# Hybrid gMLP and Mamba-2 block on eight cores: two programs by core parity, with 17 and 15 output chunks in place of 16 and 16

## What was changed

A class `Half` holds the schedule, and two are built. The even cores run no prefix and four main passes of 4, 4, 4 and 5 chunks. The odd cores run four prefix passes of 4, 4, 4 and 5 chunks and four main passes of 4, 4, 4 and 3. Each engine branches on the core's parity at the start. The flag and its multiplications go. Buffers grow from 512 to 640 positions; to make room the weight ring has 7 slots in place of 8, the convolution accumulators are 3 in place of 4, the residual tiles have 5 places of their own in place of 8 (`xt` goes, later ones land where the next pass's x was), and `xrs` and `acT` live in `gmx`. A pass of 5 chunks takes each weight block in two segments of 384 and 256 positions.

```diff
-NSLOT = 8
-NXT = 3
-NRS = 8
+W = 640
+NSLOT = 7
+NRS = 5
 NCV = 3
-NCA = 4
+NCA = 3
...
+        for p, c in enumerate(self.nc):
+            if p == self.np and p:
+                b += 1.0
+            self.start.append(b)
+            b += (176.0 if self.main(p) else 24.0) * c / 4
...
+    def segs(self, p):
+        return {3: [(0, 3)], 4: [(0, 4)], 5: [(0, 3), (3, 2)]}[self.nc[p]]
...
+    def project(self, pl, f, t, p, n, i):
+        for s in range(self.ls(p) + 1):
+            pl.put(t + 0.6 * f * s, "pj", p, n, i, s)
+            pl.put(t + (1.05 if s == self.ls(p) else 0.65) * f, "ev", p, n, i, s)
...
+HALVES = (Half((), (4, 4, 4, 5)), Half((4, 4, 4, 5), (4, 4, 4, 3)))
...
-    nc = bass.Bass("TRN2", target_bir_lowering=False)
+    nc = bass.Bass("TRN2", target_bir_lowering=False, dynamic_dma_scratch_size=4096)
...
-                    _, p, n, i = u
-                    wv = weights_here((p, n, i)).rearrange("p (k c) -> p k c", k=16)
+                    _, p, n, i, s = u
+                    lo, hi = h.seg(p, s)
+                    if s == 0:
+                        weights_here((p, n, i))
+                    wv = wview(h, (p, n, i)).rearrange("p (k c) -> p k c", k=16)
...
-                        m = e.matmul(pb(b), lhsT=wv[:, kc, :], rhs=rhs[kc], start=(kc == 0), stop=(kc == 15))
-                    m.then_inc(*on("pj", p, n, i))
+                        m = e.matmul(pb(b, 0, hi - lo), lhsT=wv[:, kc, :], rhs=rhs[kc][:, lo:hi],
+                                     start=(kc == 0), stop=(kc == 15))
+                    m.then_inc(*on("pj", p, n, i, s))
...
-                elif k == "fH":
-                    e.wait_ge(*at("Hn", 3, 7, 0))
-                    e.tensor_scalar(out=H[:].rearrange("p g n -> p (g n)"), in0=H[:].rearrange("p g n -> p (g n)"),
-                                    scalar1=cols[:, C_FLAG:C_FLAG + 1], scalar2=None, op0=ALU.mult).then_inc(*on("Hflag"))
...
+        def by_half(e, program):
+            with e.If(e.partition_id() % 2):
+                sg.half = 1
+                program(e, HALVES[1])
+            with e.Else():
+                sg.half = 0
+                program(e, HALVES[0])
```

More of the change, by code:

```diff
@@ L76, in order @@
         return [u for _, _, u in sorted(self.items)]
[L79 to L107, removed]
@@ L110, in plan_norm @@
[L110 to L216, removed]
@@ L219, in make_schedule @@
[L219 to L239, removed]
@@ L242 @@
[L242 to L261, removed]
@@ L325, with __init__, main, early @@
-BANK, BANK_FREE = bank_plan()
+class Half:
+    def __init__(self, prefix, main):
+        self.nc = list(prefix) + list(main)
+        self.np = len(prefix)
+        self.last = len(self.nc) - 1
+        self.start = []
+        b = 0.0
+        for p, c in enumerate(self.nc):
[3 more added lines that the diff above has]
+            b += (176.0 if self.main(p) else 24.0) * c / 4
+        self.xcol = [16 * 128 * sum(self.nc[:p]) for p in range(len(self.nc))]
+        self.ocol = [16 * 128 * sum(self.nc[self.np:p]) for p in range(len(self.nc))]
+        self.make_schedule()
+        self.convs = [u[1:4] for u in self.sched if u[0] == "tp"]
+        self.conv_at = {v: i for i, v in enumerate(self.convs)}
+        self.weights = []
+        for u in self.sched:
+            if u[0] == "pj" and u[4] == 0:
+                self.weights.append((u[1], u[2], u[3]))
+            elif u[0] == "vv" and u[3] == 0:
+                self.weights += [(u[1], "v", 4 * u[2] + q) for q in range(4)]
+        self.w_at = {w: i for i, w in enumerate(self.weights)}
+        self.bank_plan()
+    def main(self, p):
+        return p >= self.np
+    def early(self, p):
+        return p > self.np
+    def n(self, p):
+        return 128 * self.nc[p]
+    def segs(self, p):
+        return {3: [(0, 3)], 4: [(0, 4)], 5: [(0, 3), (3, 2)]}[self.nc[p]]
+    def seg(self, p, s):
+        c0, m = self.segs(p)[s]
+        return 128 * c0, 128 * (c0 + m)
+    def ls(self, p):
+        return len(self.segs(p)) - 1
+    def pairs(self, p):
+        return [(c, min(2, self.nc[p] - c)) for c in range(0, self.nc[p], 2)]
+    def lq(self, p):
+        return len(self.pairs(p)) - 1
+    def back2(self, p, g):
+        return (p, g - 2) if g >= 2 else (p - 1, 6 + g)
+    def back1(self, p, g):
+        return (p, g - 1) if g else (p - 1, 7)
+    def project(self, pl, f, t, p, n, i):
+        for s in range(self.ls(p) + 1):
+            pl.put(t + 0.6 * f * s, "pj", p, n, i, s)
+            pl.put(t + (1.05 if s == self.ls(p) else 0.65) * f, "ev", p, n, i, s)
+    def conv_block(self, pl, f, t, p, n, i, silu):
+        self.project(pl, f, t, p, n, i)
+        pl.put(t + 1.3 * f, "tp", p, n, i)
+        pl.put(silu, "si", p, n, i)
+    def plan_prefix(self, pl, p):
+        b, f = self.start[p], self.nc[p] / 4
+        def at(x):
+            return b + f * x
+        for g in range(8):
+            t = 3 * g
+            for j in range(2):
+                self.conv_block(pl, f, at(t + j), p, "x", 2 * g + j, at(t + j + 2.3))
+            self.conv_block(pl, f, at(t + 2), p, "B", g, at(t + 4.3))
+            for q in range(self.lq(p) + 1):
+                x = t + 5.5 + q * (1.0 if self.nc[p] == 4 else 0.7)
+                pl.put(at(x), "tr", p, g, q)
+                pl.put(at(x + 0.2), "tv", p, g, q)
+            pl.put(at(t + 8.3), "st", p, g, 0)
+            pl.put(at(t + 8.5), "hc", p, g, 0)
+        pl.put(at(0.6), "da", p)
+        pl.put(at(0.8), "dt", p)
+        pl.put(at(2.6), "db", p)
+        pl.put(at(2.8), "dw", p)
+        pl.put(at(4.2), "dx", p)
+        pl.put(at(5.9), "de", p)
+        if p == self.np - 1:
+            pl.put(at(2.0), "hk")
+        self.plan_norm(pl, p + 1, at(0.2), 0.75 * f, at(14.0), 0.55 * f)
+    def plan_norm(self, pl, p, t_sq, step_sq, t_sc, step_sc):
+        for k in range(16):
+            pl.put(t_sq + k * step_sq, "sq", p, k)
+            if self.early(p):
+                pl.put(t_sq + 0.6 + k * step_sq, "na", "x", p, k)
+            if not self.early(p) or k == 15:
+                pl.put(t_sq + 1.2 + k * step_sq, "nx", p, k)
+            pl.put(t_sc + k * step_sc, "sc", p, k)
+        pl.put(t_sq + 1.3 + 15 * step_sq, "rs", p)
+    def plan_main(self, pl, p):
+        b, f, nc, ls = self.start[p], self.nc[p] / 4, self.nc[p], self.ls(p)
+        def at(x):
+            return b + f * x
+        for j in range(4):
+            for c in range(nc):
+                t = at(11 * j + 7) + c
+                pl.put(t, "vv", p, j, c)
+                pl.put(t + 1.05, "v1", p, j, c)
+        pl.put(at(44.2), "nv", p)
+        fill = [11 * g + 3 for g in range(4)] + [11 * g + x for g in range(4, 8) for x in (3, 5, 7, 9, 10)]
+        fill += [88 + x for x in range(8)]
+        for cb in range(16):
+            tz, tu = fill[2 * cb], fill[2 * cb + 1]
+            tm = tu if cb >= 2 else 45.9 + cb
+            self.project(pl, f, at(tz), p, "gz", cb)
+            self.project(pl, f, at(tu) + 0.001, p, "gu", cb)
+            for s in range(ls + 1):
+                pl.put(at(tm + 0.9) + 0.01 * s, "mx", p, cb, s)
+                pl.put(at(tm + 1.1) + 0.01 * s, "mk", p, cb, s)
+        for g in range(8):
+            t = 11 * g
+            self.conv_block(pl, f, at(t + 0), p, "x", 2 * g, at(t + 3.6))
+            self.conv_block(pl, f, at(t + 1), p, "x", 2 * g + 1, at(t + 3.7))
+            self.conv_block(pl, f, at(t + 2), p, "B", g, at(t + 4.2))
+            self.conv_block(pl, f, at(t + 4), p, "C", g, at(t + 6.2))
+            if p == self.np and p:
+                pl.put(at(t + 3.95), "ch", p, g)
+                pl.put(at(t + 4.6), "cx", p, g)
+            for j, place in enumerate((5, 6) if g < 4 else (6, 8)):
+                self.project(pl, f, at(t + place), p, "z", 2 * g + j)
+            step = 1.2 if nc <= 4 else 0.9
+            for q, (c0, m) in enumerate(self.pairs(p)):
+                pl.put(at(t + 6.2 + step * q), "tr", p, g, q)
+                pl.put(at(t + 6.4 + step * q), "tv", p, g, q)
+                pl.put(at(t + 8.3 + (step + 0.4) * q), "st", p, g, q)
+                for c in range(m):
+                    pl.put(at(t + 8.5 + (step + 0.4) * q + 0.1 * c), "hc", p, g, c0 + c)
+            for c, x in enumerate((7.4, 8.8, 9.0, 10.4) if nc <= 4 else (7.4, 8.6, 8.8, 10.0, 10.2)):
+                pl.put(at(t + x), "hb", p, g, c)
+            for s in range(ls + 1):
+                pl.put(at(t + 7.9 + 0.1 * s), "cb", p, g, s)
+                pl.put(at(t + 9.0 + 0.1 * s), "cm", p, g, s)
+            pl.put(at(t + 2.8) if g or self.early(p) else at(t + 6.0), "br", p, g)
+            pl.put(at(t + 7.6), "ee", p, g)
+            for hl in range(4):
+                pl.put(at(t + 8.3 + 0.7 * hl), "re", p, g, hl)
+            pl.put(at(t + 11.4), "ex", p, g)
+            for s in range(ls + 1):
+                pl.put(at(t + 13.2 + s), "yf", p, g, s)
+                pl.put(at(t + 13.4 + s), "yt", p, g, s)
```

(266 more changed lines are left out.)

913 lines of the change are left out of this document (455 added, 458 removed).

## The computation

```python
def reference(x, ...):
    h = rms_norm(x, norm_w[l])
    proj = h @ w_in[l]                               # (b, s, 18464)
    u, v, z_a = proj[..., :o1], proj[..., o1:o2], proj[..., o2:o3]
    z_b, xbc, dt_raw = proj[..., o3:o4], proj[..., o4:o5], proj[..., o5:o6]
    gate_logits = proj[..., o6:].reshape(b, s, 2, D_MODEL)
    y_a = gmlp_spatial_gating(u, v, z_a, ...)        # 128-position chunks
    y_b = ssd_branch(z_b, xbc, dt_raw, ...)          # conv, then the scan below, 32 heads, 8 groups
    branch_d = jnp.einsum('bsne,ned->bsnd', jnp.stack([y_a, y_b], axis=2), w_branch[l])
    merged = jnp.sum(jax.nn.sigmoid(gate_logits + b_gate[l]) * branch_d, axis=2)
    x = x + merged @ w_out[l]
    return rms_norm(x, final_norm_w)

def step(h, inp):                                    # per chunk, in order
    st, dec = inp
    return h * dec[..., None, None] + st, h          # the state that enters each chunk
```

## Where the time went without the edit

| what | before |
|---|---|
| median of 3 runs | 3143.8 us (3142.32 to 3145.1) |
| profiled execution, span of its slowest core (core 2) | 3157.9 us |
| span of the eight cores in it | 3116.1 to 3157.9 us |
| PE busy | 3012.0 us, 95% of the span |
| PE matmuls against `sb_hT` (input projections) | 1770.9 us |
| PE matmuls against `sb_ybuf`, `sb_vm` | 450.3 and 393.1 us |
| DVE, ACT, POOL busy | 52%, 45%, 14% |
| weight loads `sb_ring<-wn` | 800 of 512 KB, 79.2% of the 16 DMA engines' span |
| HBM read | 924.24 MB, 298 GB/s over the span |

### Profiler output for the unedited kernel

One profiled execution on the slowest core, in us unless ns is written; L12 is line 12 of the kernel. 1 busy time (PEld: TensorE's weight loads), 2 busy tenths in 40 slices (PEclk: granted clock), 3 DMA queues, 4 the chain that ended last, 5 costly groups with the idle time before them and its releaser, 6 DMA issues.

```text
span 3157.9 us, 49486 instructions; the slowest of 8 cores (3116.1 to 3157.9 us)
## 1 busy us (share of the span) xinstructions
PE 3012.0 (95%) x15646; PEld 1432.6 (45%) x15950; DVE 1639.9 (52%) x2590; ACT 1406.1 (45%) x2819; POOL 441.3 (14%) x828
## 2 busy tenths in 40 slices
PE   6999999999999989999999989999999899999997
PEld 2444444444444444444444434444444344444443
DVE  3887885666521346766221556764214556662114
ACT  5577655667411136566220356664111455761011
POOL 2111111111111111111111111111111111111111
PEclk9999999999999999999999999999999888999998
...
GB/s 198 194 148 158 176 127 128 168 152 158 161 184 182 179 173 173 163 173 153 175 184 169 190 160 165 179 161 155 188 179 182 169 145 140 168 166 148 159 172 150
DMA packets 157836, 524.96 MB, mean 166 GB/s; under 512 B 17680, under 2 KB 17936, under 8 KB 153488
## 3 DMA queue, kind: packets, MB, share of 16 engines
q0 software_dynamic: 115344, 419.61, 79.2%
...
HBM read 924.24 MB, written 17.04 MB: 298 GB/s over the span
## 4 chain that ended last, share of the span: by engine, by line
PE 61%; DVE 14%; ACT 9%; issue 8%; DMA 7%; SPq 1%; DVEq 1%; ACTq 0%; POOL 0%; POOLq 0%
PE ps L646 55%; DVE sb_cacc L1155 5%; PE ps L664 3%; DMA sb_ring<-wn 2%; DMA out<-sb_yac 2%; DMA sb_ybuf<-x_all 2%; ACT sb_dec L979 2%; ACT sb_e L969 1%; DVE sb_scT L1234 1%; ACT sb_cacc L878 1%; ACT L969 1%; ACT sb_dec L985 1%; DMA sb_dec<-acd 1%; SPq L506 1%; DVE sb_hT L1043 1%
## 5 line engine op out<-in xcount | busy, mean ns | idle before, releaser
L646 PE MATMUL ps<-sb_hT,sb_ring 128*128 128x512 bf16 x7745 | 1770.9, 383 | 26.5 <-ACT sb_gz L890 8.8
L646 PEld LDWEIGHTS ps<-sb_hT,sb_ring 128*128 128x128 bf16 x7936 | 773.3, 98 | 935.9 <-issue 87.8
L558 POOL DMA_DIRECT2D sb_ring<-wn x800 | 425.0, 533 | 2671.3 <-PE ps L646 2276.8
L1155 DVE SCALAR_TENSOR_TENSOR sb_cacc<-sb_xpre,sb_cols,sb_cacc 128x512 f32<-128x512 f32 x672 | 503.0, 750 | 261.0 <-ACT sb_cacc L878 212.5
L646 PE MATMUL ps<-sb_ybuf,sb_ring 128*128 128x512 bf16 x2010 | 450.3, 379 | 2.0
L1132 DVE TENSOR_TENSOR sb_dec<-sb_dec,ps 128x512 f32<-128x512 f32 x128 | 88.0, 687 | 596.9 <-PE ps L646 596.9
L646 PE MATMUL ps<-sb_vm,sb_ring 128*128 128x512 bf16 x1753 | 393.1, 380 | 2.3
L895 ACT ACTIVATE sb_dec<-ps,sb_cols 128x512 f32<-128x512 f32 x128 | 87.9, 687 | 689.1 <-PE ps L646 689.0
L646 PEld LDWEIGHTS ps<-sb_ybuf,sb_ring 128*128 128x128 bf16 x2048 | 200.1, 98 | 241.9
L646 PEld LDWEIGHTS ps<-sb_vm,sb_ring 128*128 128x128 bf16 x1792 | 174.3, 98 | 205.8 <-issue 2.3
L664 PE MATMUL ps<-sb_ring,sb_hT 128*128 128x512 bf16 x996 | 253.4, 407 | 12.0 <-DMA sb_ring<-wn 8.2
...
## 6 DMA issues: line engine op xcount, KB each, us to landing
sb_ring<-wn POOLq DMA_DIRECT2D x800, 512.0 KB, 8.8
...
```

Source lines behind the costliest of these rows:

```text
L558: e.dma_start(out=ring[:, i % NSLOT, :], in_=wn[block_of(name, n)]).then_inc(*on("w%d" % (i % NSLOT), WEIGHTS[i], by=16))
L646: m = e.matmul(pb(b), lhsT=wv[:, kc, :], rhs=rhs[kc], start=(kc == 0), stop=(kc == 15))
L1155: e.scalar_tensor_tensor(out=cacc[:, m % NCA, :], in0=xpre[:, m % NCV, t:t + 512], scalar=cols[:, C_CW + 32 * t + ci:C_CW + 32 * t + ci + ...
```

## Measured

The kernel now needs 3.1% more time.

The changed kernel is slower: 1.0308 times the time before, 95% interval [1.0287, 1.0328].

What follows compares the result with a forecast made beforehand. TensorE was taken to bound the main passes, with DMA nearly as full. Odd cores' 139 us less gave 3005 us; 10 to 20 us lost in the last pass and a few us of small items made 3020, range 2990 to 3070.

Steps and rivals of the forecast that it cites:

- A main pass of four chunks keeps its length, 664 us: Odd cores' full main passes: each was taken at 664 us, as read from x tile loads in the kernel before.
- The even cores end early, the odd ones gain a quarter of a prefix pass and lose a quarter of a main pass: 139 us less, 3005 us: Whole kernel: odd cores set the end, gaining at most 27 us of prefix and losing 166 us of main pass.
- the small items: Seven slots, two segments in the last prefix pass and short instructions' fixed costs add a few us; lost flags return a few.
- The three-chunk pass runs into the DMA rate of 191 GB/s: Odd cores' last main pass: 498 us would want 204 GB/s; at 191 it takes 534 us; 10 to 20 us loss expected.
- the 508 to 518 expected: Length in us of the odd cores' last main pass: 498 us plus an expected loss of 10 to 20 us.
- Seven slots cost a few us: Weight ring: seven slots, counted with segments and short instructions, were to take a few us more in all.
- the way to the slow side that I had named: Odd cores' main passes: weight waits of 25 us in each of three, short pass loses 100: 3180 us; slower given 0.03.

## Looking back

### Why the prediction was wrong

The main cause: **the wider decay rows cut one broadcast from runs of 8 KB into runs of 2 KB, and beside the stream of weight loads it then lands 9 us later (19.3 us in place of 10.1), in a loop with one buffer that had only some 3 us to spare (estimated below).** The broadcast copies the four decay rows of a group of heads from HBM to all 128 partitions, once for each of eight groups in a pass. With the rows packed again and nothing else touched, the changed kernel took 3030 to 3036 us in place of 3239 to 3242; with the rows cut and nothing else touched, the kernel before took 1.0652 times its time [1.0631, 1.0673]. The division of work was worth about 105 us, and the runs cost about 205.

Point by point:

- *A main pass of four chunks keeps its length, 664 us.* This is the step that failed. That length rested on a loop that the change had touched: full passes of the odd cores took 711 us. Against the changed kernel with its rows packed again, the first main pass lost 41 us, the next two 46 each, and the short last pass some 74. The loop runs from the product on DVE through the broadcast and the decays on ACT to the next product, once for each of eight groups. It was just covered by the eleven projections beside it, a round taking 41 to 45 us; with a broadcast of 19 to 24 us the rounds at the start of a pass take 51 to 54, and ACT's wait for the broadcast grew from 10.0 to 188.3 us. TensorE waits because ACT, held up by the broadcast, takes its results late: the wait for one such kind of result alone grew from 8.8 to 62.9 us. How much the loop had to spare is an estimate: the broadcast came 9.2 us later and a pass of eight rounds lost 46 us, 5.8 us a round, so about 3 us; the kernel before with its rows cut (9.7 us later, 51 to 52 us a pass) gives the same. I had read the sums of TensorE's waits, where the loop doesn't show because it didn't bind, and the queue's bytes, which hadn't changed.
- *The even cores end early, the odd ones gain a quarter of a prefix pass and lose a quarter of a main pass: 139 us less, 3005 us.* Right. With the rows packed again the odd cores ended at 3020.6 to 3034.1 us, the even ones at 2882.4 to 2889.8. Together with the small items the sum said 3020; it was about 13 us short.
- *The three-chunk pass runs into the DMA rate of 191 GB/s.* Not so where I feared it. In the gates' part of that pass, with the rows packed again, TensorE has no gap while DMA writes 202 to 227 GB/s (below). Its waits for weights in the whole pass are 7.5 us in the first part and 7.1 us in the output projection at the end; most of the loss is in the first part, where TensorE is busy 78.69 of 100 us. There the chain of waits shows outputs of the pass before, 10.6 and 12.9 us, on the way to the first groups. The pass took some 546 us (its first projection starts at 2467.8 us, its last ends at 3013.8), not the 508 to 518 expected; no run isolated why.
- *Seven slots cost a few us.* Nearly right: put into the kernel before, with one accumulator less and the smaller descriptor area, they cost 1.0038 [1.0021, 1.0055], about 12 us. TensorE's waits for weights sum to 55.1 us in the changed kernel, 34.6 with the rows packed again and 8.2 before. So the way to the slow side that I had named, 3180 us by waits for weights, had the right sign, fell 60 us short and was in the main wrong in kind.

The changed kernel with its rows packed again, by window (PE, PEld, DVE, ACT, POOL, clock, DMA share, GB/s): first the start of the scan in the last pass, then its gates:

```profile
2500.00:2600.00 100.00, 78.69 (x450) 43.62 (x451) 53.03 (x96) 58.87 (x140) 14.85 (x29) 0.88 0.82 169
...
2800.00:2850.00 50.00, 50.00 (x310) 30.11 (x308) 9.04 (x17) 10.90 (x16) 10.31 (x20) 1.00 1.05 202
...
2900.00:2950.00 50.00, 50.00 (x309) 30.11 (x308) 7.77 (x14) 5.81 (x10) 10.02 (x19) 1.00 1.06 227
```

The start of that pass on the chain of waits:

```profile
2484.92 10.62 DMA out<-sb_e
...
2518.17 12.90 DMA out<-sb_scT
```

Why cut runs land late can be narrowed down from where the time is. The packets' own time on the hardware queue rose from 11.1% of 3157.9 us to 13.0% of 3346.6 us when only the runs were cut: 84.5 us on 16 engines, 0.11 us for each of 12288 packets, or 2.6 us for the 24 more that an engine gets in one broadcast. The landing rose by 9.7 us. And when the weight loads shrank to 32 of 2048 columns, the same cut cost 1.2 us of landing and no time at all (3079.7 against 3080.3 us, one run each); there the share of the packets rose from 10.5 to 11.6%, by the same working 1.1 us in one broadcast, which is about the whole 1.2. So most of the delay needs the weight stream beside it. An estimate fits: a weight packet takes 0.35 us (79.2% of 3157.9 us on 16 engines, over 115344 packets), and 24 more turns of 0.35 us are 8.3 us. The pair doesn't separate waiting for turns from a memory that is busier. The packets' own time speaks for the second as the smaller part, since it grew by 2.6 us of 9.7 with the stream and by 1.1 us without it; that the rest is waiting for turns is argued, not shown.

The Trainium skill (DMA: Bandwidth & Descriptors, Queues, rings and completion order) says that each DMA engine goes round the queues with work and drains a whole packet of one, typically 9 to 17 descriptors, before it turns to the next. The direction agrees with the 19.8 us against 10.1 here; whether a turn is one descriptor or a packet of several, no run here shows.
